# Weighing the cached values of the sample rows: narrow matmuls per head, or GpSimd products and wide matmuls

### What is the reference?

```python
# per group g of (window, dilation) = (128, 1), (512, 4), (2048, 16); 4 heads of 64 columns
s = jnp.einsum('bthc,btkhc->bhtk', q, kg) * scale      # 8 samples, 4 new rows, 128 cached keys (and the new ones)
lse = jax.nn.logsumexp(s, axis=-1)
p = jnp.exp(s - lse[..., None])
o = jnp.einsum('bhtk,btkhc->bthc', p, vg)              # the values, weighed by the probabilities
...
wts = jax.nn.softmax(jnp.stack(lses, axis=0), axis=0)  # the three groups are joined
attn = jnp.einsum('gbth,gbthc->bthc', wts, jnp.stack(outs, axis=0))
gates = jax.nn.sigmoid(z[..., GATE_OFF:] + b_gate)
merged = gates[..., :D] * (pool_out @ w_branch_pool) + gates[..., D:] * (attn @ w_branch_attn)
```

### Which lines change?

GpSimd now weighs the cached values of a sample: it multiplies each group's values by the probabilities, spread over the 64 columns of a head, and adds the three groups into an accumulator with keys on the partitions, 128 x 1024. That is five GpSimd operations for each sample. ScalarE and VectorE split the accumulator into a high and a low part, and TensorE adds over the partitions: the stationary operand is a 128 x 32 slice of `pick` with a single column of ones, so that sample b falls on row b, and the moving operand is 512 columns, four matmuls for each sample. They stand in the gate matmuls of a later round. The probabilities are divided by their sum before they are used. The loop over eight rounds is written out on TensorE, ScalarE and VectorE.

```diff
--- before.py
+++ after.py
...
@@ -254,6 +254,8 @@
         ce = sb("ce", [P, NG, NH])
         cwt = sb("cwt", [P, NG, NH])
         ctot = sb("ctot", [P, NH])
+        sacc = [sb(f"sacc{s}", [P, NT, GW]) for s in range(2)]
+        pick = sb("pick", [P, 2 * NB + TS], F32R)
         assert sb.end() <= Y
         sb = at(V)
...
@@ -704,17 +708,19 @@
             load_ga(0)
             sp.wait_ge(tp_done[1], PAIR_GA)
             sp.dma_start(ba_stage[:, :, :], w_ba).then_inc(ba_in, 16)
+            sp.wait_ge(ats_out, 16)
+            sp.wait_ge(s_lo, LO0 + NB - 1)
+            sp.dma_start(sacc[0][0:NB, :, :].rearrange("b t c -> b (t c)"), ats.rearrange("(b r) d -> b (r d)", b=NB)).then_inc(new_in, 16)
             load_ga(1)
 
-            sp.wait_ge(ats_out, 16)
-            sp.dma_start(sat[:, :], ats.rearrange("(r h) d -> r (h d)", h=NH)).then_inc(s_rows_in, 16)
+            sp.wait_ge(s_oT, 2)
             sp.dma_start(gpost[:, :], io["norm_mix_post"][0].partition_broadcast(P)).then_inc(gain_in, 16)
             sp.dma_start(gb2[:, :], io["norm_ffn_pre"][0].partition_broadcast(P)).then_inc(gain_in, 16)
             load_ga(2)
             load_ga(3)
 
 
-            sp.wait_ge(c_turned, 4)
+            sp.wait_ge(c_turned, 4 + 1)
             for k in range(KC):
                 if k == 4:
                     sp.wait_ge(ba_split, 2)
...
@@ -910,8 +916,36 @@
             state(io["pool_p"][0, 0], pnat[0:HIST, :])
             for b in range(NB):
                 state(io["pool_s"][0, b, HIST - NT:HIST, :], pnat[HIST + NT * b:HIST + NT * (b + 1), :])
-            pool.wait_ge(s_oT, 2)
+
+
+            def cached_values(b):
+
+                acc = sacc[b % 2]
+
+                def weights(g):
+                    return sPT[:, g, b * NT * NH:(b + 1) * NT * NH]
+                pool.wait_ge(sv_in[0], 16 * (b + 1))
+                if b >= 2:
+                    pool.wait_ge(s_lo, LO0 + b - 1)
+                pool.tensor_tensor(acc[:, :, :].rearrange("p t (h d) -> p t h d", d=DH),
+                                   vt[0][:, 0:1, :].rearrange("p t (h d) -> p t h d", d=DH).to_broadcast([P, NT, NH, DH]),
+                                   weights(0).rearrange("p (t h) -> p t h", h=NH).unsqueeze(3).to_broadcast([P, NT, NH, DH]),
+                                   ALU.mult).then_inc(s_pv, 1)
+                for g in range(1, NG):
+                    pool.wait_ge(sv_in[g], 16 * (b + 1))
+                    v = vt[g][:, :, :].rearrange("p t (h d) -> p (t h) d", d=DH)
+                    pool.tensor_tensor(v, v, weights(g).unsqueeze(2).to_broadcast([P, NT * NH, DH]), ALU.mult).then_inc(s_mul, 1)
+                    pool.wait_ge(s_mul, MUL0 + 2 * b + g)
+                    pool.wait_ge(s_pv, NG * (b + 1) + g)
+                    pool.tensor_tensor(acc[:, :, :], acc[:, :, :], vt[g][:, :, :], ALU.add).then_inc(s_pv, 1)
+            pool.memset(pick[:, :].bitcast(F32), 0.0).then_inc(pool_set, 1)
+            pool.wait_ge(pool_set, 2)
+            pool.memset(pick[:, NB:NB + 1].bitcast(F32), 1.0).then_inc(pool_set, 1)
+            pool.wait_ge(s_oT, 1)
             pool.dma_start(ats, oacc[:, :]).then_inc(ats_out, 16)
+            pool.wait_ge(s_pT_out, 1)
+            for b in range(NB):
+                cached_values(b)
 
             def sums(f):
 
@@ -1174,7 +1208,7 @@
                                     ident[0:NB * HIST, 0:NB * HIST])
             last.then_inc(pool_hist_t, 1)
             channels(0, 1, KC, hT_hi, hT_lo, p_out_lo, 0)
-            pe.wait_ge(s_exp, 1)
+            pe.wait_ge(s_norm, NORM0 + 1)
             for g in range(NG):
                 last = pe.transpose(PS[:, 7, g * P:(g + 1) * P], P_[:, g * P:(g + 1) * P], ident[:, :])
             last.then_inc(s_turned, 1)
@@ -1193,31 +1227,28 @@
 
 
 
-            def weigh_cached(j):
-                for g in range(NG):
-                    pe.wait_ge(sv_in[g], j * 16 + 16)
-                    for h in range(NH):
-                        if g == 0:
-                            rows = sPT[:, 0, :].rearrange("p (b t h) -> p b t h", t=NT, h=NH)[:, bass.ds(j, 1), :, h]
-                            out = PS[0:DH, 6, 0:P].rearrange("p (b t h) -> p b t h", t=NT, h=NH)[:, bass.ds(j, 1), :, h]
-                            last = pe.matmul(out.rearrange("p b t -> p (b t)"), vt[0][:, 0, h * DH:(h + 1) * DH],
-                                             rows.rearrange("p b t -> p (b t)"), start=True, stop=True)
-                            continue
-                        for t in range(NT):
-                            r = j * (NT * NH) + (t * NH + h)
-                            last = pe.matmul(PS[0:DH, 6, bass.ds(r + g * P, 1)], vt[g][:, t, h * DH:(h + 1) * DH],
-                                             sPT[:, g, bass.ds(r, 1)], start=True, stop=True)
-                    last.then_inc(s_pv, 1)
+            def weigh_cached(b):
+
+                if b == 0:
+                    pe.wait_ge(pool_set, 3)
+                    pe.wait_ge(p_nat, 1)
+                pe.wait_ge(s_lo, LO0 + b + 1)
+                for i, x in enumerate((sh, sl)):
+                    for half in range(2):
+                        last = pe.matmul(PS[0:TS, 6 + half, :], pick[:, NB - b:NB - b + TS], x[:, half * 512:(half + 1) * 512],
+                                         start=(b == 0 and i == 0), stop=(b == NB - 1 and i == 1))
+                last.then_inc(s_sample, 1)
             channels(PAIR_GP, 1, 4, poolT_hi, poolT_lo, merge_done, 1)
-            weigh_cached(0)
-            with pe.Fori(1, KC) as j:
-                channels(j + PAIR_GP, 0, KC, hT_hi, hT_lo, sig_done, j + 1)
+            for j in range(1, KC):
+                early = {1: lambda: weigh_cached(j - 2)} if j >= 2 else None
+                channels(j + PAIR_GP, 0, KC, hT_hi, hT_lo, sig_done, j + 1, early)
                 channels(j + PAIR_GP, 1, 4, poolT_hi, poolT_lo, merge_done, j + 1)
-                weigh_cached(j)
+            weigh_cached(NB - 2)
 
 
             def turn_attn(i):
                 pe.wait_ge(c_done, 2 * i + 2 + 1)
+                pe.wait_ge(s_oT, 2)
                 pe.wait_ge(c_lo, i + 1)
                 for x in range(2):
                     for c in range(2):
@@ -1225,15 +1256,13 @@
                                             an[:, 2 * i + x, c * P:(c + 1) * P], ident[:, :])
                 last.then_inc(c_turned, 1)
 
-            def turn_heads():
-                pe.wait_ge(s_oT, 1)
-                pe.transpose(PS[:, 6, NG * P:NG * P + DH], oT[:, :], ident[0:DH, 0:DH]).then_inc(s_turned, 1)
-
             def turn_sample():
-                pe.wait_ge(s_rows_in, 16 * (NG * NH + 2 * NT * NH + 1))
+                pe.wait_ge(s_oT, 2)
                 pe.wait_ge(c_lo, 4 + 1)
                 for c in range(2):
-                    last = pe.transpose(PS[:, 7, c * TS:(c + 1) * TS], sat[:, c * P:(c + 1) * P], ident[0:TS, 0:TS])
+                    for t in range(NT):
+                        last = pe.transpose(PS[:, 7, (c * NT + t) * NB:(c * NT + t + 1) * NB], sacc[0][0:NB, t, c * P:(c + 1) * P],
+                                            ident[0:NB, 0:NB])
                 last.then_inc(c_turned, 1)
 
             def branch(j, bank):
@@ -1255,7 +1284,7 @@
             pe.wait_ge(merge_done, KC + 1)
             pe.wait_ge(p_nat, 1)
             channels(PAIR_GA, 0, KC, hT_hi, hT_lo, sig_done, KC + 1,
-                     {1: turn_heads, 3: lambda: turn_attn(0), 6: lambda: turn_attn(1)})
+                     {3: lambda: weigh_cached(NB - 1), 5: lambda: turn_attn(0), 7: lambda: turn_attn(1)})
             channels(PAIR_GA, 1, KC, hT_hi, hT_lo, merge_done, KC + 1,
                      {1: lambda: turn_attn(2), 4: lambda: turn_attn(3), 7: turn_sample})
             branch(0, 0)
@@ -1605,19 +1634,28 @@
             act.activation(pnat[:, :], PS[0:HIST + TS, 7, :], ACT.Copy).then_inc(p_nat, 1)
 
 
+            def high_sample(b):
+
+                act.wait_ge(s_pv, NG * (b + 1) + 3)
+                if b:
+                    act.wait_ge(s_sample, SAMPLE0 + b)
+                act.activation(sh[:, :], sacc[b % 2][:, :, :].rearrange("p t c -> p (t c)"), ACT.Copy).then_inc(s_hi, 1)
+
             def gate(j, last):
                 nxt = (PAIR_GA, KC) if last else (j + (PAIR_GP + 1), 4)
                 split_tw(nxt[0], 0, KC)
                 act.wait_ge(tp_done[0], j + (PAIR_GP + 1))
                 act.wait_ge(merge_done, j + 1)
                 act.activation(sg[:, :], PS[:, 0:3, 0:BW], ACT.Sigmoid, bias=bgate[:, bass.ds(j, 1)]).then_inc(sig_done, 1)
+                if j:
+                    high_sample(j - 1)
                 split_tw(nxt[0], 1, nxt[1])
 
                 act.wait_ge(c_diff, j + 1)
                 act.activation(ce[:, :, :], cd[:, :, :], ACT.Exp, scale=SCALE).then_inc(c_exp, 1)
-            with act.Fori(0, KC - 1) as j:
-                gate(j, False)
-            gate(KC - 1, True)
+            for j in range(KC):
```

(65 more changed lines are left out.)

### What does the profiler show before the change?

The page is one execution under the profiler, slowest core; times in us unless marked ns, Lnnn a source line. Parts: engine busy times, 40 slices in busy tenths (PEclk is TensorE's granted clock), DMA queues, the critical chain, the costliest instruction groups (busy, mean ns, idle before and its releaser), DMA issues.

```text
span 1565.7 us, 26850 instructions
## 1 busy us (share of the span) xinstructions
PE 1524.1 (97%) x10067; PEld 1415.8 (90%) x10067; DVE 898.4 (57%) x1545; ACT 583.8 (37%) x1084; POOL 300.0 (19%) x293
## 2 busy tenths in 40 slices
PE   7999999999999999999997999999999999999997
PEld 7889999989999999997877999999999998788875
DVE  6575465657332233226558777777777775554644
ACT  7233132333222122114445444444444444453432
POOL 1124133340100000000124333333333320000000
PEclk9999999999999899999998999999999999999999
DMA  7234455451332432304114666655662138665471
GB/s 259 59 109 132 142 174 173 141 173 35 112 113 69 121 110 67 121 14 135 71 45 125 218 218 199 219 191 188 220 221 83 64 111 300 226 216 177 157 243 66
DMA packets 145809, 227.65 MB, mean 145 GB/s; under 512 B 14011, under 2 KB 116441, under 8 KB 144831
## 3 DMA queue, kind: packets, MB, share of 16 engines
q1 hardware_dynamic: 136711, 203.97, 40.8%
q0 software_dynamic: 8736, 22.08, 3.8%
q10 hardware_dynamic: 288, 0.59, 0.1%
HBM read 196.46 MB, written 74.34 MB: 173 GB/s over the span
## 4 chain that ended last, share of the span: by engine, by line
PE 91%; DVE 4%; DMA 2%; ACT 1%; issue 1%; SPq 0%; ACTq 0%; DVEq 0%
PE PS L1323 28%; PE PS L1144 19%; PE PS L1389 13%; PE PS L1039 9%; PE PS L1282 6%; PE PS L1020 4%; PE PS L1208 2%; PE PS L1096 2%; PE PS L1068 1%; PE PS L1384 1%; PE PS L1082 1%; PE PS L1252 1%; PE PS L1001 1%; DMA as_stage<-acts 1%; PE PS L1052 1%
## 5 line engine op out<-in xcount | busy, mean ns | idle before, releaser
L1323 PE MATMUL PS<-h_lo,wr_hi 128*128 128x264 f32 x1056 | 216.7, 286 | 0.0
L1323 PEld LDWEIGHTS PS<-h_lo,wr_hi 128*128 128x128 f32 x1056 | 165.6, 190 | 0.0
L1323 PE MATMUL PS<-t_hi,wr_hi 128*128 128x264 f32 x704 | 149.9, 292 | 7.6 <-DVE h_lo L2296 4.1
L2334 DVE TENSOR_TENSOR wd_lo<-wd_stage,wd_hi 128x1024 fp32r<-128x1024 f32 x66 | 80.8, 1224 | 118.3 <-ACT as_hi L1762 118.2
L1323 PE MATMUL PS<-h_hi,wr_hi 128*128 128x264 f32 x704 | 145.5, 288 | 0.7 <-DVE cext L2362 0.5
L1323 PE MATMUL PS<-t_hi,wr_lo 128*128 128x264 f32 x704 | 145.3, 286 | 0.0
L2020 DVE TENSOR_TENSOR tw_lo<-tw_stage,tw_hi 128x1024 fp32r<-128x1024 f32 (+1 forms) x28 | 32.6, 1166 | 177.7 <-ACT tw_hi L1533 177.5
L1323 PEld LDWEIGHTS PS<-t_hi,wr_hi 128*128 128x128 f32 x704 | 110.8, 191 | 9.1 <-DVE h_lo L2296 4.7
L1761 ACT ACTIVATE wd_hi<-wd_stage 128x1024 fp32r<-128x1024 f32 x66 | 69.8, 1057 | 130.9 <-PE PS L1389 76.6
L1144 PE MATMUL PS<-hT_hi,tw_hi 128*128 128x352 f32 x480 | 111.2, 342 | 1.8 <-issue 1.8
L1323 PEld LDWEIGHTS PS<-h_hi,wr_hi 128*128 128x128 f32 x704 | 108.9, 189 | 3.5 <-DVE wr_lo L2286 0.7
(11 more groups left out here) (317 smaller groups left out, 3444.3 us busy)
## 6 DMA issues: line engine op xcount, KB each, us to landing
wd_stage<-in_ffn_w_down SPq DMA_DIRECT2D x66, 512.0 KB, 3.6
tw_stage<-in_ffn_w_up SPq DMA_DIRECT2D x88, 256.0 KB, 4.8
out_k_s<-in_cache_k_w SPq DMA_DIRECT2D x8, 2044.0 KB
out_v_s<-in_cache_v_w SPq DMA_DIRECT2D x8, 2044.0 KB
qb<-zs SPq DMA_DIRECT2D x24, 512.0 KB, 5.1
acts<-cact POOLq DMA_DIRECT2D x22, 528.0 KB, 9.4
tw_stage<-in_w_in SPq DMA_DIRECT2D x20, 512.0 KB, 5.3
as_stage<-acts SPq DMA_DIRECT2D x44, 192.0 KB, 3.9
```

The costliest lines, as they stand in the source:

```text
L1323: last = pe.matmul(PS[:, bank + b, 0:BH], w[slot][:, k, :], x[:, k, b * BH:(b + 1) * BH], start=(k == 0 and j == 0), stop=(k == HK - 1 and ...
L2334: dve.tensor_tensor(wd_lo[slot][:, :], wd_stage[slot][:, :], wd_hi[slot][:, :].bitcast(F32), ALU.subtract)
```

### How fast was the old version?

| | us |
|---|---|
| median of three runs | 1568.97 (1567.08 to 1569.8) |
| profiled execution, its span | 1565.7 |
| TensorE matmul busy | 1524.1 (97%) |
| VectorE busy | 898.4 (57%) |
| ScalarE busy | 583.8 (37%) |
| GpSimd busy | 300.0 (19%) |
| TensorE's share of the chain that ended last | 91% |
| mean granted TensorE clock, as a share of full speed | 0.982 |

### Did it help?

Run time stayed within half a per cent, up by 0.5%.

The changed kernel took 1575.32 us, the median of four runs (1572.79 to 1577.34), beside 1568.03 us for the kernel before. The ratio to the kernel before is 1.005, with an interval of 1.0038 to 1.0063: slower by half a per cent, where 1526 us was forecast. The ratios of the experiments are to the kernel before as well.

The account below looks back on a forecast made before the run. TensorE was taken to bound the gate loop: 51.5 us of narrow matmuls removed, less 7.5 for wide ones and 2.7 of waiting, saves about 41 us. Expected 1526 us, between 1519 and 1535.

Parts of the forecast that it names:

- The narrow matmuls cost 51.5 us, and all of it goes; the wide ones cost 7.5.: Gate loop, TensorE: narrow matmuls, 6.4 us a sample, 51.5 for eight, go; 32 matmuls of 512 columns add 7.5 us.
- A sample's five GpSimd operations take about 12 us and fit into a round.: Gate loop, GpSimd: five 128 x 1024 operations a sample, about 12 us, inside a round of some 18.5 us.
- The rival: Gate loop: broadcast operands double GpSimd's operations to 4.9 us, GpSimd sets the round, about 1572 us; slower given 0.03.
- GpSimd is idle there, and the other engines have the time free.: Gate loop: GpSimd has no work there; ScalarE and VectorE have about one microsecond each free for the split.
- The split of a sample's sum costs VectorE about a microsecond, which it has free.: Gate loop: splitting a sample's accumulator into high and low parts takes about one microsecond of VectorE's free time.
- TensorE waits 2.7 us for the low part of the last sample.: Last sample: low part waits for `combine`, 6.9 us after the round's matmuls; TensorE arrives after 5.4 us, waits some 2.7.

### Why was the prediction wrong?

The forecast was 1526 us, and the kernel took 1575.32. The main cause: VectorE's joining of the prompt's attention groups (`combine`) ran beside GpSimd's new operations and grew from 4.3 to 11.7 us in most rounds, and the weights of the next gate round are asked for behind it in SyncE's queue. They came late, a round took 24.5 us where TensorE has work for 18.4, and TensorE waited 33.9 us for ScalarE's sigmoid, which stands behind the weights' split, and 7.8 us for the split of a sample's sum. With the weights asked for from ScalarE's queue, and `combine` as slow as before that edit, the kernel took 1529.86 us and a round 18.40 us, so that the forecast's range, 1519 to 1535 us, fits a kernel whose weights come in time; with GpSimd writing constants and reading nothing it took 1522.56 us.

- *The narrow matmuls cost 51.5 us, and all of it goes; the wide ones cost 7.5.* Right in size. A round of 24.08 us became one of 18.39 us where nothing held TensorE up, and the four wide matmuls of a sample took 0.92 us, 7.4 for eight. The gain was there and was taken back by waits, and by what follows a wait: part of the 51.5 us was that TensorE's matmuls start slowly behind the narrow ones, and after the waits they did so again (granted clock 0.50 of full speed for 4.5 us in one round, 1.22 us for three matmuls in place of 0.65). TensorE's busy time fell by 28.5 us, where the sum lets expect some 42 (51.5, less 1.8 of it that was idle, less 7.4); the difference, some 14 us, is an estimate of what the slow starts took.
- *A sample's five GpSimd operations take about 12 us and fit into a round.* Right in size: 2.22, 1.90, 2.39, 1.90 and 2.38 us in one round, 10.8 together. The rival, in which products with a broadcast operand take twice as long (4.9 us) and GpSimd sets the round, did not come true; that the time ended near the 1572 us given for it is chance. GpSimd itself waited 82.3 us.
- *GpSimd is idle there, and the other engines have the time free.* This is the step that failed. It added up each engine's own time and took a free engine for one that costs the others nothing. `combine` is a chain of short steps with both operands in SBUF, and such a step waited until the GpSimd operation beside it had ended: 1.82 us for 4 columns, against 0.16 us before. With GpSimd's work cut into quarters the same step took 0.54 us, `combine` 9.05 us, and the kernel 1553.49 us. So it is the length of one GpSimd operation that counts, and not a shared rate. The Trainium skill says this in "SBUF — State Buffer", section "Who interferes with whom": a VectorE instruction with two SBUF inputs contends with a GpSimd instruction that reads SBUF, not with one that only writes it; the contention is an exclusive lock, and the order of issue decides who blocks. The runs agree in each part: 1.82 us beside a product, 0.54 beside a quarter of one, 0.16 beside a fill; and a GpSimd product that began while a VectorE split with two SBUF operands was running took 2.22 us in place of 1.90.
- *The split of a sample's sum costs VectorE about a microsecond, which it has free.* It had, but the end of that split also releases GpSimd, which had been waiting for the buffer, just as `combine` begins. The two therefore met in every round from the second to the last but one.
- *What a longer `combine` would do* was not asked. It was read only for the last sample. The steps that wait for each other in a round form a circle: the weights' split on ScalarE, its sigmoid, VectorE's splits and the product with the gate (7.40 us together), then `combine`, SyncE's request for weights (0.86) and their transfer (4.52). Without `combine` this is 12.8 us; with 4.2 us for it 17.0 us, under TensorE's 18.4; with the 9.05 us of the run in quarters 21.8, where 22.00 was measured; and with 11.74 us it is 24.5. In the kernel before, a round of 24.08 us hid it.
- *TensorE waits 2.7 us for the low part of the last sample.* A wait of that size is there where nothing else holds the loop, but another: 2.5 us for the last product with the gate, and 0.6 us or less for the last sample's low part. In the changed kernel 7.3 us fall on the sample before the last, whose split stands behind the late weights of the attention gate.
- *The loop over the rounds, written out on three engines,* was given no price, rightly: the kernel before with that edit alone took 1567.89 us, a ratio of 0.9997 (0.9978 to 1.0016).

The run with the weights moved ahead in SyncE's own queue took 1535.24 us. It is not a clean proof, since it delayed GpSimd's start too and thereby shortened `combine` in most rounds.

### What carries over to other kernels?

Before work goes to an idle GpSimd, look at what VectorE does at that moment: short steps with two operands in SBUF each waited out a whole GpSimd operation that reads (1.82 us for a step of 0.16), so a chain of them grows by about one such operation for each step or two, as long as GpSimd has any. Then follow what stands behind that chain, down to the in-order queue that asks for the next weights, and close the circle: where its sum is longer than the busiest engine's work, as here with 24.5 against 18.4 us, the circle sets the round. A load that depends on nothing but a free buffer should not stand in a queue behind a wait for something else.

### What was not expected of the hardware?

A VectorE copy of one operand was held up as well: `an<-cnum`, 128x256, took 0.29 us alone and 2.38 us beside a GpSimd addition, in the run with the weights ahead in SyncE's queue. The reciprocal, which has one operand too, stayed at 0.18 us beside an addition in the changed kernel. The timeline of the run with the weights ahead:

```profile
500.04 2.46 POOL L940 TENSOR_TENSOR sacc<-sacc,vt 128x1024 f32<-128x1024 f32 x1
500.27 2.38 DVE L2208 COPY an<-cnum 128x256 f32<-128x256 f32 x1
```

The same section of the Trainium skill's "SBUF — State Buffer" names copies among the operations that can take both of VectorE's ports and so contend; this row agrees.

The GpSimd product with the probabilities, each repeated over 64 adjacent columns, was faster than its addition of two full operands, 1.90 against 2.4 us for 128x1024, and a fill of that size took 0.95 us. Not every broadcast helps: of the 24 products in the kernel before, which took 2.36 us or more each, eight repeat an operand over the four new rows. Why the one is faster stays open.
